# Expert layer: down weights in 2 MB loads in the loop, residual and bias sums between two loops, extra places for the third pair

## What was changed

Down weights lie in blocks of four rows to a partition instead of two. In the looped pairs a load takes both chunks of such a block (2 MB, 16 KB to a partition); the first three pairs and the last keep loads of 1 MB with 8 KB to a partition. Pair 2 leaves the loop, is written out like pair 1 and uses the extra places as that does. TensorE's loop is split in two at pair 8, and the three remaining `add_h` and the four `add_down_bias` stand between the two instead of in the last pair. With four rows to a partition the transposes of the activations read every fourth column instead of every second.

```diff
@@ -46,9 +46,10 @@
 DENSE = O0 + O_CHUNKS
 UP_CHUNKS, DOWN_CHUNKS = 8, 4
 PAIR_CHUNKS = 2 * (UP_CHUNKS + DOWN_CHUNKS)
-UP_ROWS, DOWN_ROWS = 2, 2
+UP_ROWS, DOWN_ROWS = 2, 4
 UP_LOAD, DOWN_LOAD = 2, DOWN_ROWS // 2
-FIRST, SECOND, STEADY, LAST, SPILL = range(5)
+FIRST, EARLY, STEADY, LAST, SPILL = range(5)
+EARLY_PAIRS = 2
 
 
 LCW, SCW, SCB, LCB, BA = 0, 32, 96, 112, 120
@@ -270,7 +271,7 @@
 
             if kind == FIRST and RING <= n < 2 * UP_CHUNKS:
                 return n
-            if kind == SECOND and 4 <= n < 8:
+            if kind == EARLY and 4 <= n < 8:
                 return RING + n - 4
             return n % RING
 
@@ -283,13 +284,13 @@
 
         def up_loads(kind):
 
-            if kind == SECOND:
+            if kind == EARLY:
                 return [(0, 1), (1, 1)] + [(n, 2) for n in range(2, 2 * UP_CHUNKS, 2)]
             size = 2 if kind in (FIRST, LAST) else UP_LOAD
             return [(n, size) for n in range(0, 2 * UP_CHUNKS, size)]
 
         def down_loads(kind):
-            size = 1 if kind == LAST else DOWN_LOAD
+            size = DOWN_LOAD if kind in (STEADY, SPILL) else 1
             return [(n, size) for n in range(2 * UP_CHUNKS, PAIR_CHUNKS, size)]
 
         def load_count(p, kind, n):
@@ -300,12 +301,12 @@
             if kind == FIRST:
                 return now
             now += of_kind(FIRST)
-            if kind == SECOND:
-                return now
-            now += of_kind(SECOND)
+            if kind == EARLY:
+                return now + (p - 1) * of_kind(EARLY)
+            now += EARLY_PAIRS * of_kind(EARLY)
             if kind == STEADY:
-                return p * of_kind(STEADY) + (now - 2 * of_kind(STEADY))
-            now += (PAIRS - 3) * of_kind(STEADY)
+                return p * of_kind(STEADY) + (now - (1 + EARLY_PAIRS) * of_kind(STEADY))
+            now += (PAIRS - 2 - EARLY_PAIRS) * of_kind(STEADY)
             if kind == LAST:
                 return now
             return p * of_kind(SPILL) + (now + of_kind(LAST) - PAIRS * of_kind(SPILL))
@@ -319,16 +320,16 @@
             at = n - 2 * UP_CHUNKS
             if kind == LAST:
                 return at // 4, at % 4
-            return (at % 2, at // 2) if DOWN_ROWS == 2 else (at // 2 % 2, at // 4 * 2 + at % 2)
+            return (at % 2, at // 2) if DOWN_ROWS == 2 or kind in (FIRST, EARLY) else (at // 2 % 2, at // 4 * 2 + at % 2)
 
         def down_chunk(kind, b, m):
             return next(n for n in range(2 * UP_CHUNKS, PAIR_CHUNKS) if down_part(kind, n) == (b, m))
 
-        def turn_of(n):
-
-            if n < 2 * UP_CHUNKS:
+        def turn_of(kind, n):
+
+            if n < 2 * UP_CHUNKS or kind == LAST:
                 return n
-            b, m = down_part(STEADY, n)
+            b, m = down_part(kind, n)
             return 2 * UP_CHUNKS + 2 * m + b
 
         def used(eng, p, n):
@@ -448,35 +449,39 @@
                 load_up((0, 1), FIRST, n, 2)
 
 
-            for n, size in up_loads(SECOND):
-                if n < 4:
-                    used(sp_, 0, n + size - 1)
-                    load_up((2, 3), SECOND, n, size)
-            for n, size in down_loads(FIRST):
-                used(sp_, 0, n + size - 1 - RING)
-                load_down((0, 1), FIRST, n, size)
-            for n, size in up_loads(SECOND):
-                if 4 <= n < 8:
-                    used(sp_, 0, n + size - 1 + 8)
-                    load_up((2, 3), SECOND, n, size)
-            for n, size in down_loads(SECOND):
-                if n < 20:
-                    used(sp_, 0, turn_of(n + size - 1))
-                    load_down((2, 3), SECOND, n, size)
-            for n, size in up_loads(SECOND):
-                if n >= 8:
-                    used(sp_, 0, turn_of(n + size - 1 + RING)) if n < RING else used(sp_, 1, n + size - 1 - RING)
-                    load_up((2, 3), SECOND, n, size)
-            for n, size in down_loads(SECOND):
-                if n >= 20:
-                    used(sp_, 1, n + size - 1 - RING)
-                    load_down((2, 3), SECOND, n, size)
+            def early_pair(p):
+
+                experts = (2 * p, 2 * p + 1)
+
+                def loads(items, load, start, stop, free):
+                    for n, size in items:
+                        if start <= n < stop:
+                            free(n + size - 1)
+                            load(experts, EARLY, n, size)
+
+                ups, downs = up_loads(EARLY), down_loads(EARLY)
+                if p == 1:
+                    loads(ups, load_up, 0, 4, lambda n: used(sp_, 0, n))
+                    for n, size in down_loads(FIRST):
+                        used(sp_, 0, n + size - 1 - RING)
+                        load_down((0, 1), FIRST, n, size)
+                    loads(ups, load_up, 4, 8, lambda n: used(sp_, 0, n + 8))
+                else:
+                    loads(ups, load_up, 0, 4, lambda n: used(sp_, p - 1, n + RING))
+                    loads(ups, load_up, 4, 8, lambda n: used(sp_, p - 1, n))
+                loads(downs, load_down, 16, 20, lambda n: used(sp_, p - 1, n))
+                loads(ups, load_up, 8, 12, lambda n: used(sp_, p - 1, n + RING))
+                loads(ups, load_up, 12, 16, lambda n: used(sp_, p, n - RING))
+                loads(downs, load_down, 20, 24, lambda n: used(sp_, p, n - RING))
+
+            for p in range(1, 1 + EARLY_PAIRS):
+                early_pair(p)
 
             def refill(p, kind, experts):
 
                 for n, size in up_loads(kind):
                     if n < RING:
-                        used(sp_, p - 1, turn_of(n + size - 1 + RING))
+                        used(sp_, p - 1, turn_of(STEADY, n + size - 1 + RING))
                     else:
                         used(sp_, p, n + size - 1 - RING)
                     load_up(experts, kind, n, size)
@@ -485,7 +490,7 @@
                     load_down(experts, kind, n, size)
 
 
-            with sp_.Fori(2, PAIRS - 1) as p:
+            with sp_.Fori(1 + EARLY_PAIRS, PAIRS - 1) as p:
                 refill(p, STEADY, (p * 2, p * 2 + 1))
             refill(PAIRS - 1, LAST, (EXPERTS - 2, EXPERTS - 1))
             sp_.wait_ge(tables_made, 1)
@@ -1316,12 +1321,12 @@
                     pe.wait_ge(y_made["dve"], p - 1 if kind == SPILL else p)
 
                 def in_second(k):
-                    if k == 1 and kind in (SECOND, STEADY):
-                        combine(p - 1, FIRST if kind == SECOND else STEADY)
+                    if k == 1 and kind in (EARLY, STEADY):
+                        combine(p - 1, FIRST if kind == EARLY and p == 1 else STEADY)
 
                 up_bias(p, 0)
                 gate_up(p, kind, 0, lambda k: None)
-                if kind == SECOND:
+                if kind == EARLY:
                     pe.wait_ge(hot_made, 1)
                 up_bias(p, 1)
                 gate_up(p, kind, 1, in_second)
@@ -1357,12 +1362,6 @@
 
             def last_experts(p):
 
-                def in_first(k):
-                    if k in (1, 3, 5):
-                        add_h((k + 1) // 4, (k + 1) // 2 % 2)
-                    if k == 7:
-                        add_down_bias(0, 0)
-
                 def in_second(k):
                     if k == 1:
                         combine(p - 1, STEADY)
@@ -1378,10 +1377,6 @@
                                                      pick_gate[:, t, SLOTS * b:SLOTS * (b + 1)], ident[:, :],
                                                      start=True, stop=True, skip_group_check=True)
                         last.then_inc(put_turned, 1)
-                    if k == 5:
-                        for t, half in ((0, 1), (1, 0), (1, 1)):
-                            add_down_bias(t, half)
-
                 def down(b, bank, between):
 
                     for m in range(DOWN_CHUNKS):
@@ -1411,7 +1406,7 @@
                 pe.wait_ge(y_made["act"], p)
                 pe.wait_ge(y_made["dve"], p)
                 up_bias(p, 0)
-                gate_up(p, LAST, 0, in_first)
+                gate_up(p, LAST, 0, lambda k: None)
                 up_bias(p, 1)
                 gate_up(p, LAST, 1, in_second)
                 pe.wait_ge(actT_made, p * 2 + 1)
@@ -1438,7 +1433,7 @@
                 last = pe.transpose(turned[0:EXPERTS, S + t * P:S + (t + 1) * P], gate_tab[:, t, 0:EXPERTS], ident[:, :])
             last.then_inc(spill_filled, 1)
 
-            experts(1, SECOND)
+            experts(1, EARLY)
 
 
             pe.wait_ge(xsel_made, 6)
@@ -1452,7 +1447,16 @@
 
             pe.wait_ge(down_bias_landed, 16)
             pe.wait_ge(tables_made, 1)
-            with pe.Fori(2, PAIRS - 1) as p:
+            for p in range(2, 1 + EARLY_PAIRS):
+                experts(p, EARLY)
+            with pe.Fori(1 + EARLY_PAIRS, PAIRS // 2) as p:
+                experts(p, STEADY)
+            for t in range(T):
+                for half in range(2):
+                    if t + half > 0:
+                        add_h(t, half)
```

(2 more changed lines are left out.)

## The program it belongs to

```python
def expert_block(args):
    xb, e = args
    gu = xb @ w_gate_up[e] + b_gate_up[e]          # w_gate_up[e]: 1024 x 2048, float32, 8 MB
    g_ = jnp.minimum(gu[..., ::2], SWIGLU_LIMIT)
    u_ = jnp.clip(gu[..., 1::2], -SWIGLU_LIMIT, SWIGLU_LIMIT)
    act = (u_ + 1.0) * (g_ * jax.nn.sigmoid(SWIGLU_ALPHA * g_))
    return act @ w_down[e] + b_down[e]             # w_down[e]: 1024 x 1024, float32, 4 MB
...
h = h + moe_ffn(rmsnorm(h, norm_moe[l]), ...)      # the gated sum over the experts, added to h
return rmsnorm(h, norm_final)
```

## The kernel as it stood

| what | value |
|---|---|
| median of 3 runs | 1290.13 us (1288.48 to 1290.21) |
| the profiled execution's own time | 1291.35 us |
| its span | 1289.2 us, granted TensorE clock 0.989 |
| PE busy | 1184.0 us (92%) |
| DVE, ACT, POOL busy | 28%, 20%, 18% |
| moved by DMA | 454.51 MB, mean 353 GB/s |
| TensorE's wait for gate/up weights, 400 us to the end | 33.3 us in 40 waits |
| SyncE's wait for places that TensorE frees | 258.7 + 250.0 + 195.9 us |

### Its profile

The page is one execution under the profiler, slowest core; times in us unless marked ns, Lnnn a source line. Parts: engine busy times, 40 slices in busy tenths (PEclk is TensorE's granted clock), DMA queues, the critical chain, the costliest instruction groups (busy, mean ns, idle before and its releaser), DMA issues.

```text
span 1289.2 us, 15517 instructions
## 1 busy us (share of the span) xinstructions
PE 1184.0 (92%) x6148; PEld 629.1 (49%) x6148; DVE 356.9 (28%) x699; ACT 255.2 (20%) x393; POOL 229.5 (18%) x113
## 2 busy tenths in 40 slices
PE   6989999999899999999998989998898989899997
PEld 6978997888734434343342423232332424232332
DVE  3568865534412211121121112020210211120101
ACT  4776554455300000000000000000000000000002
POOL 6749956773300000000000000000000000000000
PEclk9999999999899999999999999999999999999998
DMA  7635624455989999999999999999999999999995
GB/s 218 213 99 163 196 99 134 161 193 225 357 354 425 423 404 427 424 429 423 429 422 430 427 426 425 427 425 426 427 424 429 423 430 423 430 423 427 426 423 214
DMA packets 81188, 454.51 MB, mean 353 GB/s; under 512 B 9904, under 2 KB 38752, under 8 KB 48256
## 3 DMA queue, kind: packets, MB, share of 16 engines
q1 hardware_dynamic: 79408, 452.85, 86.5%
q10 hardware_dynamic: 1744, 1.14, 0.3%
HBM read 452.92 MB, written 1.05 MB: 352 GB/s over the span
## 4 chain that ended last, share of the span: by engine, by line
PE 55%; DMA 20%; POOL 10%; issue 10%; DVE 3%; ACT 1%; POOLq 0%; SPq 0%; DVEq 0%; ACTq 0%
PE misc L1300 22%; DMA ring<-in_w_gate_up_dram 20%; PE misc L1349 16%; POOL w_lo L556 10%; PE misc L1256 5%; PE wide L985 2%; PE wide L963 2%; PE wide L1268 1%; PE misc L1285 1%; PE wide L992 1%; PE misc L1393 1%; DVE scratch L1844 1%; DVE scratch L1860 1%; ACT scratch L872 1%; PE misc L1310 1%
## 5 line engine op out<-in xcount | busy, mean ns | idle before, releaser
L1300 PE MATMUL misc<-ring,scratch 128*64 128x512 f32 x1984 | 449.1, 600 | 33.5 <-DMA ring<-in_w_gate_up_dram 33.3
L1300 PEld LDWEIGHTS misc<-ring,scratch 128*64 128x64 f32 x1984 | 137.2, 137 | 326.4 <-issue 274.5
L556 POOL TENSOR_TENSOR w_lo<-ring,w_hi 128x1024 fp32r<-128x1024 f32 x88 | 223.2, 2553 | 102.4 <-ACT w_hi L641 102.2
L1349 PE MATMUL misc<-ring,scratch 128*64 128x512 f32 x960 | 209.3, 594 | 11.3 <-ACT scratch L872 11.3
L1843 DVE TENSOR_SCALAR scratch<-misc 128x512 f32<-128x512 f32 x32 | 22.1, 692 | 520.7 <-PE misc L1300 520.7
L1349 PEld LDWEIGHTS misc<-ring,scratch 128*64 128x64 f32 x960 | 69.6, 137 | 140.7 <-issue 138.9
L641 ACT ACTIVATE w_hi<-ring 128x1024 fp32r<-128x1024 f32 x88 | 92.6, 1057 | 76.0 <-PE wide L963 48.9
L963 PE MATMUL wide<-aT_hi,w_hi 128*128 128x256 f32 x384 | 79.4, 289 | 3.6 <-DVE aT_lo L1509 3.6
L963 PE MATMUL wide<-aT_lo,w_hi 128*128 128x256 f32 x384 | 78.6, 287 | 0.0
L1256 PE MATMUL misc<-scratch,h 128*128 128x128 f32 x512 | 66.6, 290 | 10.0 <-DVE scratch L1844 8.4
L1256 PEld LDWEIGHTS misc<-scratch,h 128*128 128x128 f32 x512 | 63.6, 202 | 13.5 <-issue 12.1
(11 more groups left out here) (286 smaller groups left out, 989.0 us busy)
## 6 DMA issues: line engine op xcount, KB each, us to landing
ring<-in_w_gate_up_dram SPq DMA_DIRECT2D x123, 2048.0 KB, 23.2
ring<-in_w_down_dram SPq DMA_DIRECT2D x128, 1024.0 KB, 24.7
ring<-in_w_in_dram SPq DMA_DIRECT2D x20, 1024.0 KB, 5.4
ring<-in_w_kv_dram SPq DMA_DIRECT2D x8, 1024.0 KB, 5.2
ring<-in_w_out_dram SPq DMA_DIRECT2D x8, 1024.0 KB, 5.0
ring<-in_w_q_dram SPq DMA_DIRECT2D x4, 1024.0 KB, 5.0
ring<-in_w_o_dram SPq DMA_DIRECT2D x4, 1024.0 KB, 5.1
xbc<-in_w_gate_up_dram SPq DMA_DIRECT2D x2, 2048.0 KB, 11.6
```

What stands on the lines that cost most here:

```text
L556: pool.tensor_tensor(w_lo[:, n % UNITS, :, :], slot_view(slot)[:, KH * half:KH * (half + 1), :], w_hi[:, n % UNITS, :, :], ALU.subtract).t ...
L1300: last = pe.matmul(ps[SLOTS * half:SLOTS * (half + 1), n * BANK:(n + 1) * BANK], xsel[:, k, SLOTS * b:SLOTS * (b + 1)], src[:, at:at + BAN ...
L1349: last = pe.matmul(pair_ps[0][SLOTS * b:SLOTS * (b + 1), n * BANK:(n + 1) * BANK], actT[:, b, f % 4, SLOTS * (f // 4):SLOTS * (f // 4 + 1) ...
```

## On the chip

New time over old: 0.9961, so close to no change.

The changed kernel took 1285.58 us (median of 11 runs, 1282.10 to 1287.03) against 1290.14 us (11 runs, 1288.48 to 1291.75): a ratio of 0.9961, interval 0.9953 to 0.9969, about 5 us faster.

A forecast was written before the change was run, and what follows sets the result against it. The prediction took the DMA engines to bound the looped pairs. It summed 6 (wide loads) + 7 (sums) + 1 (third pair) - 2 (new wait) = 12 us gained, so 1278 us, range 1271 to 1286.

The forecast's parts named there:

- two large terms: 6 us from wider down loads in twelve looped pairs, and nearly all 7 us from taking the sums out of the last pair.
- What bounds the loop: Looped pairs: DMA engines set the pace, share 1.01 at 426 GB/s; a pair takes 59.00 us, TensorE busy 53.20.
- Wide loads, 0.5 us a pair, 6 us in all: Looped pairs: down weights go from about 417 to 430 GB/s, 20 us to 19.5 a pair, 6 us in twelve.
- The sums, nearly all of 7 us: Last pair: without its sums TensorE would end at 1272.3 instead of 1279.25, transfers near 1270.6; nearly all 7 us return.
- The sums, free in the middle: Between the loops: the 7 us cost nothing, as TensorE has 5.8 us slack a pair and over 20 us of loads queued.
- The third pair, 1 us: Third pair: four more places remove a small gap in the transfers, 1 us gained.
- The new wait, 2 us paid once: Down stage ahead of the last pair: third and fourth 2 MB load needed at 17.4 us, landing about 19.7; 2 us lost.
- The sum: Whole kernel: 6 + 7 + 1 - 2 = 12 us gained, so 1278 us.
- The way to slower: Looped pairs: 16 KB rows no faster, queue dry 1 us each; 12 + 2 lost against 7 + 1, 1296 us; slower 0.06.

## Looking back

### Why the prediction missed: right about the way, but its two large terms were sized too large

The main cause of the gain is that the seven sums no longer stand in the last pair. Moved alone, they brought the kernel from 1290.86 to 1287.59 us; with everything else of the change but the sums left in the last pair it took 1291.49 us beside 1290.49, no gain at all. The wide down loads alone cost 3.2 us. They shorten the end only once the last pair is limited by the transfers, and together with the third pair's extra places they then bring another 1.2 us by the ratios to the kernel before (1285.58 us), 3.0 us when timed again (1284.22 us).

- **What bounds the loop.** The forecast said the DMA engines, and that the kernel gets faster. That held: the DMA share of a looped pair stays at 1.01, and a pair went from 59.03 to 58.73 us.
- **Wide loads, 0.5 us a pair, 6 us in all. This step failed in size.** It was read from the uneven slices of one single pair, about 417 GB/s for 8 KB rows against 430. The measured gain is 0.30 us a pair (59.03 to 58.73), 3.6 us in twelve. If gate/up weights move at 428 GB/s in both kernels, the 8 MB of down weights moved at an estimated 422 GB/s before. Rows of 16 KB and loads of 2 MB came together, so which of the two gives the gain is not shown.
- **The sums, nearly all of 7 us. This step failed in size too.** It put the end of the transfers near 1270.6 us and 1.8 us of work, the last chunk's, behind it. Both were too little. The DMA engines don't stop together: the full rate ended at 1270.1 us, but the last bytes came at 1272.0, and 1270.6 comes out only if the two slices of 194 and 33 GB/s in which the transfers run out are counted as if they moved at the full rate. And the last chunk is not what TensorE waits for: wherever the transfers set the end, the last load in the chain of waits is the sixth of eight down chunks, and 7.5 us of work follow it, with the first expert's part of the output (1.9 us) ahead of the last two chunks. By that the last down product closes 2.9 to 3.3 us behind the last bytes. So TensorE's lag of 7.3 us could shrink to 3.1, 4.2 us and not 7; with the sums moved alone the kernel took 3.3 us less. The Trainium skill, "DMA: Bandwidth & Descriptors", section "Why a DMA increments its semaphore by 16 and not by 1", has it that up to 16 engines finish a load independently and its semaphore is complete only with the last. The trace agrees that they finish apart: the changed kernel's rate falls from 437 to 22 GB/s over the last 2.6 us.
- **The sums, free in the middle.** Nearly so in the traces: the two pairs around them became 0.3 to 0.4 us longer than without the sums. By the ratios of medians the sums cost 1.4 to 3.2 us there; that difference is open.
- **The third pair, 1 us.** The forecast took it as a small plus beside the wide loads. In fact the wide loads open the gap before the third pair, from 2.1 to 4.8 us of full rate, and the extra places bring it down to 1.5 us. Without them the changed kernel took 1.3 to 2.7 us longer, with overlapping intervals; its traced stage from pair 1 on took 2.1 to 3.1 us longer. Against the kernel before the gap is only 0.6 us smaller.
- **The new wait, 2 us paid once.** It came as forecast, 2.3 us in the middle of the down stage. It comes in most looped pairs (10 waits), but only the one before the last pair lies on the path. It is what makes the wide loads alone slower than before (1294.10 against 1290.86 us): counted from pair 1 the transfers ended only about 1 us earlier, as the wider gap takes 2.7 us of what the rate gains, and TensorE, which limits the last pair, began the half of the down stage behind the wait 1.8 us later than before and needed as long from there (68.5 us against 68.4). The traced stage from pair 1 on was 2.3 us longer, the medians 3.2 us. In the changed kernel's two traces TensorE waits 1.5 and 0.3 us for loads behind that wait, so there the two limits nearly meet.
- **The sum.** With the measured terms, 3.6 of rate, 0.6 of gap and 4.2 of lag, it is 8.4 us instead of 12. The expert stage (from pair 1 to the end) of the two traced executions was 6.6 and 7.6 us shorter; part of the rest is the run-out of the transfers, 2.6 us instead of 1.9, and the 0.3 to 0.4 us at the sums. The medians fell by 4.6 and 6.3 us, and what lies between them and the traces is open. Without the sums anywhere the kernel took 1283.00 us, 1.2 to 2.6 us below the changed one, so in some executions the sums may still cost something between the loops, but neither trace of the changed kernel shows a gap in the transfers there.

The way to slower that the forecast named, 16 KB rows that move no faster and a queue that runs dry in every looped pair, did not occur: from 520 us on the DMA share of the changed kernel stays at 1.01.

### What to carry to other kernels

Where two limits run side by side to the end, the gains of two parts of a change do not add: read how far the one lags behind the other (here 7.3 us between the last bytes and the last product) and count no more than that minus the lag that is left where the loads set the end (3.1 us here). To find that lag, look for the load that the work behind it really waits for: here it was the third from the end, not the last. Larger loads cost places before they gain rate, so look first for the one stretch where the queue already runs dry, and price the rate from two stretches of several hundred microseconds, not from slices of one pair. Little is left in the rate here: the Trainium skill, "DMA: Bandwidth & Descriptors", section "Where 436 GB/s comes from", gives a ceiling of 435 GB/s for the ports of SBUF, by which a pair's 25.17 MB would take an estimated 57.9 us, 0.9 us less than the 58.73 measured. The same passage has a limit of about 358 GB/s from HBM bind such loads; here one core's loads moved at 428 GB/s, and the measurement decides.

### What the runs showed of the hardware

A wait of 2.3 us was sometimes enough to halve TensorE's clock. In the kernel with the wide loads alone, TensorE was busy 0.24 us of the two ahead of 1212 us, and the clock then fell; stretches of it, with length, PE busy, granted clock, DMA share and GB/s:

```profile
1210.00:1212.00 2.00, 0.24 (x2) 1.00 1.00 426
1212.40:1214.00 1.60, 1.48 (x5) 0.64 1.03 440
1214.00:1216.00 2.00, 2.00 (x8) 0.50 0.96 410
1216.00:1218.00 2.00, 2.00 (x10) 0.94 1.02 434
1218.00:1220.00 2.00, 2.00 (x12) 1.00 1.00 426
```

0.50 is 1.2 GHz. The 32 products behind the wait took 8.80 us there. In the changed kernel's first trace the same wait of 2.3 us, one pair before the last, left the clock at 1.00 and they took 7.08 us; in its second trace the clock fell (0.52 from 1210.8 to 1213 us) and they took 8.79. Of twelve stretches of 60 us from 520 us on, the changed kernel's traces show a granted clock of 0.97 in five each, the kernel before in none. It cost the changed kernel no time that shows, as the transfers set its pace: from pair 1 on the trace with the fall was the shorter one, 873.3 us against 874.3.

A wait is not needed for a fall: in the last pair of the kernel before the clock stood at 0.50 from 1259 to 1261 us with TensorE busy throughout, and 16 products took 5.28 us instead of 3.6. What decides between a fall and none, these runs don't settle.
